# Attention heads: softplus and weight stages over 1280 columns at once instead of bank by bank

### What is the reference?

```python
z = jnp.einsum('bhqd,bhkd->bhqk', q_blk, k_pre) * (HEAD_DIM ** -0.5)
log_1m_beta = jnp.where(causal, jax.nn.log_sigmoid(-z), 0.0)
tail = lax.cumsum(log_1m_beta, axis=3, reverse=True) - log_1m_beta
a = jnp.where(causal, jnp.exp(jax.nn.log_sigmoid(z) + tail), 0.0)
return jnp.einsum('bhqk,bhkd->bhqd', a, v_pre)
```

### What does the change do?

The three exponentials, the three logarithms and the three roundings of softplus become one operation each over all 1280 columns; so do the three subtractions on VectorE. For the weights the rounding and the subtraction become one each. The absolute values, VectorE's max-and-add and the exponentials that give the weights stay by bank, as they read PSUM. Each merged operation waits for all three banks and raises its semaphore by 3.

```diff
                     act.activation(e, Z[b][:, 0:Z_W[b]], ACT.Abs).then_inc(absz, 1)
-                    act.wait_ge(absz, 3 * hd + b + 1)
-                    act.activation(e, e, ACT.Exp, scale=-1.0).then_inc(exp_z, 1)
-                    act.wait_ge(exp_z, 3 * hd + b + 1)
-                    act.activation(e, e, ACT.Ln, bias=1.0).then_inc(lnz, 1)
-                for b in range(3):
-                    c = slice(512 * b, 512 * b + Z_W[b])
-                    act.wait_ge(sp_full, 3 * hd + b + 1)
-                    act.activation(sp_r[0][:, c], spf[:, c], ACT.Copy).then_inc(sp_hi, 1)
+                act.wait_ge(absz, 3 * hd + 3)
+                act.activation(el, el, ACT.Exp, scale=-1.0).then_inc(exp_z, 3)
+                act.wait_ge(exp_z, 3 * hd + 3)
+                act.activation(el, el, ACT.Ln, bias=1.0).then_inc(lnz, 3)
+                act.wait_ge(sp_full, 3 * hd + 3)
+                act.activation(sp_r[0], spf, ACT.Copy).then_inc(sp_hi, 3)
...
                         act.activation(el[:, c], Z[b][:, 0:Z_W[b]], ACT.Exp).then_inc(a_exp, 1)
-                        act.wait_ge(a_exp, 3 * hd + b + 2)
-                        act.activation(sp_r[0][:, c], el[:, c], ACT.Copy).then_inc(a_hi, 1)
+                    act.wait_ge(a_exp, 3 * hd + 4)
+                    act.activation(sp_r[0], el, ACT.Copy).then_inc(a_hi, 3)
...
             def softplus_lo(hd):
-                for b in range(3):
-                    c = slice(512 * b, 512 * b + Z_W[b])
-                    dve.wait_ge(sp_hi, 3 * hd + b + 1)
-                    dve.tensor_tensor(sp_r[1][:, c], spf[:, c], plain(sp_r[0][:, c]), SUB).then_inc(sp_lo, 1)
+                dve.wait_ge(sp_hi, 3 * hd + 3)
+                dve.tensor_tensor(sp_r[1], spf, plain(sp_r[0]), SUB).then_inc(sp_lo, 3)
...
-                    for b in range(3):
-                        c = slice(512 * b, 512 * b + Z_W[b])
-                        dve.wait_ge(a_hi, 3 * hd + b + 1)
-                        dve.tensor_tensor(sp_r[1][:, c], el[:, c], plain(sp_r[0][:, c]), SUB).then_inc(a_lo, 1)
+                    dve.wait_ge(a_hi, 3 * hd + 3)
+                    dve.tensor_tensor(sp_r[1], el, plain(sp_r[0]), SUB).then_inc(a_lo, 3)
```

### What does the profiler show before the change?

One profiled execution on the slowest core, in us unless ns is written; L12 is line 12 of the kernel. 1 busy time (PEld: TensorE's weight loads), 2 busy tenths in 40 slices (PEclk: granted clock), 3 DMA queues, 4 the chain that ended last, 5 costly groups with the idle time before them and its releaser, 6 DMA issues.

```text
span 1100.4 us, 15349 instructions
## 1 busy us (share of the span) xinstructions
PE 1075.7 (98%) x5018; PEld 897.6 (82%) x5018; DVE 622.2 (57%) x1049; ACT 516.3 (47%) x942; POOL 9.2 (1%) x29
## 2 busy tenths in 40 slices
PE   9999999999999998999998999999999999999997
PEld 8888888888888787888887777888888888888786
DVE  4554445444222787797979879654445445433655
ACT  6433333333222547686868845433333334333546
POOL 1000000000020000000000000000000000000000
PEclk9999999999999998999999999999999999999999
DMA  5433333333333232232322122333333334444002
GB/s 173 115 96 95 95 96 94 102 100 96 95 95 96 68 96 52 76 76 70 79 59 56 56 74 70 104 96 95 96 99 90 105 115 135 152 134 143 1 20 77
DMA packets 102196, 100.24 MB, mean 91 GB/s; under 512 B 7600, under 2 KB 85744, under 8 KB 102160
## 3 DMA queue, kind: packets, MB, share of 16 engines
q1 hardware_dynamic: 102160, 99.77, 30.9%
HBM read 94.44 MB, written 2.10 MB: 88 GB/s over the span
## 4 chain that ended last, share of the span: by engine, by line
PE 85%; ACT 7%; DVE 5%; issue 3%; DVEq 0%; ACTq 0%; POOL 0%; POOLq 0%
PE bank L1379 26%; PE bank L1381 26%; PE bank L1380 26%; PE bank L1721 1%; ACT scratch L663 1%; PE bank L1706 1%; ACT scratch L661 1%; ACT big L649 1%; DVE w_r L906 1%; PE bank L1401 1%; ACT w_r L499 1%; ACT scratch L721 0%; ACT scratch L665 0%; ACT big L650 0%; PE bank L1739 0%
## 5 line engine op out<-in xcount | busy, mean ns | idle before, releaser
L906 DVE TENSOR_TENSOR w_r<-w_raw,w_r 128x512 fp32r<-128x512 f32 x332 | 225.7, 690 | 377.6 <-ACT w_r L499 377.3
L499 ACT ACTIVATE w_r<-w_raw 128x512 fp32r<-128x512 f32 x332 | 205.0, 629 | 407.7 <-PE bank L1381 402.2
L1379 PE MATMUL bank<-xg,w_r 128*128 128x512 f32 x890 | 350.0, 393 | 1.4 <-DVE xg L946 1.1
L1380 PE MATMUL bank<-xg,w_r 128*128 128x512 f32 x890 | 346.8, 390 | 0.0
L1381 PE MATMUL bank<-xg,w_r 128*128 128x512 f32 x890 | 346.7, 390 | 0.0
L1379 PEld LDWEIGHTS bank<-xg,w_r 128*128 128x128 f32 x890 | 167.4, 188 | 37.3 <-issue 2.5
L1381 PEld LDWEIGHTS bank<-xg,w_r 128*128 128x128 f32 x890 | 167.3, 188 | 35.0
L1380 PEld LDWEIGHTS bank<-xg,w_r 128*128 128x128 f32 x890 | 167.5, 188 | 34.4 <-issue 0.7
L1379 PE MATMUL bank<-big,w_r 128*128 (+1 forms) x416 | 163.6, 393 | 3.4 <-DVE big L1081 2.3
L1381 PE MATMUL bank<-big,w_r 128*128 (+1 forms) x416 | 162.4, 390 | 0.0
L1380 PE MATMUL bank<-big,w_r 128*128 (+1 forms) x416 | 162.4, 390 | 0.0
(11 more groups left out here) (177 smaller groups left out, 998.3 us busy)
## 6 DMA issues: line engine op xcount, KB each, us to landing
w_raw<-in_ffn_w_gate SPq DMA_DIRECT2D x88, 256.0 KB, 2.8
w_raw<-in_ffn_w_up SPq DMA_DIRECT2D x88, 256.0 KB, 2.8
w_raw<-in_ffn_w_down SPq DMA_DIRECT2D x88, 256.0 KB, 2.7
w_raw<-in_w_in SPq DMA_DIRECT2D x36, 256.0 KB, 3.0
scratch<-in_w_ple_gate SPq DMA_DIRECT2D x16, 256.0 KB, 3.2
w_raw<-in_w_in SPq DMA_DIRECT2D x24, 128.0 KB, 2.2
big<-big SPq DMA_DIRECT2D x24, 128.0 KB, 2.2
scratch<-in_x SPq DMA_DIRECT2D x4, 512.0 KB, 7.4
```

What stands on the lines that cost most here:

```text
L499: act.activation(w_slot(0, slot, 0, 4 * P), w_raw[:, slot, :], ACT.Copy).then_inc(w_hi, 1)
L906: dve.tensor_tensor(w_slot(1, slot, 0, 4 * P), w_raw[:, slot, :], plain(w_slot(0, slot, 0, 4 * P)), SUB).then_inc(w_lo, 1)
L1379: pe.matmul(dst, w_hi_ap, m_hi, start=start, stop=False, skip_group_check=True)
L1380: pe.matmul(dst, w_lo_ap, m_hi, start=False, stop=False, skip_group_check=True)
```

### How fast was the old version?

| what | value |
|---|---|
| time, median of 3 | 1102.9 us |
| profiled execution | 1102.16 us, span 1100.4 us |
| TensorE matmul busy | 1075.7 us (98%) |
| VectorE busy | 622.2 us (57%) |
| ScalarE busy | 516.3 us (47%) |
| chain that ended last | PE 85%, ACT 7%, DVE 5%, issue 3% |
| mixer heads | about 425 to 640 us of the span |

### Faster or slower?

Slower: a run takes 0.62% more time than it did.

The kernel after takes 1109.2 us (median of four runs, 1108.57 to 1109.69), against 1102.87 us before; the ratio is 1.0062, 95% interval 1.0049 to 1.0074. It is slower by about 6.3 us, while ScalarE and VectorE do less work. The ratio is not that of the medians, and the two can differ by some hundredths of a per cent.

The account below looks back on a forecast made before the run. TensorE (98% busy) bounds most of the kernel, but in every second head the path runs through the softplus. 7.5 us for softplus and 0.8 for weights make 8.3, less a little slack: 1110.4 us, range 1106.0 to 1113.5.

Parts of the forecast that it names:

- a chain through ScalarE and VectorE in every second head: Attention heads, from 477.53 us on: the waits run through the softplus, so a longer softplus is paid in full.
- TensorE's projection hides the longer stage in the others: Odd heads before the last: TensorE's projection covers the longer softplus, so nothing is added there.
- The length of the new stage: Softplus of a head, first absolute value to end of low parts: 8.6 us against 7.1, so 1.5 more.
- slack: A little taken off the 8.3 us sum of the terms, with no place in the kernel named.
- five heads at 1.5 us: Softplus of heads 0, 2, 4, 6 and the last, on the path: 5 x 1.5 = 7.5 us more.
- The weights: Merged rounding and subtraction of the weights: 4.3 us against 3.5 in the last head, about 0.8 more; even heads nothing.
- The way to the other side: Fixed parts saved free the even heads' queues: about 1.0 us off each of four tiles, 1099 us; faster by over 0.2% 4%.

### Why was the prediction right, and which terms were off?

The main cause of the 6.3 us is that ScalarE and VectorE no longer overlap in the softplus of the heads whose softplus lies on the path that the end waits for. With the softplus merged alone the kernel took 1109.72 us against 1102.63; with the weights merged alone, 1103.10. A head's softplus stage, from its first absolute value on ScalarE to the end of its last subtraction on VectorE, grew from 7.10 us to 8.71.

The prediction said that the end follows a chain through ScalarE and VectorE in every second head, although TensorE is 98% busy over the kernel, and that TensorE's projection hides the longer stage in the others. Both held. With the softplus merged only in heads 1, 3 and 5 the kernel took 1103.12 us, though each stage there grew by 1.4 us; merged only in heads 0, 2, 4 and 6 it took 1107.65. The busy share told nothing of this; the chain of waits did.

The length of the new stage was forecast as 8.6 us from durations at 512 and 256 columns, and measured as 8.71. Most of the growth comes from one place: the rounding on ScalarE (1.27 us) and the subtraction on VectorE (1.49 us) at the stage's end ran bank by bank past each other and now stand in line. Those two merged alone made the stage 1.23 us longer and the kernel 4.5 us slower. The exponential and the logarithm merged alone made the stage only 0.18 us longer. The time was 1102.30 us, no measurable difference, with 1.15 us more over the eight heads in the profile: ScalarE saves time of its own, and VectorE can catch up as long as the rounding is still done by bank.

The two halves together cost more than their sum. A part of this is the stage itself (1.61 us more against 1.23 + 0.18): each merge sets another stretch, as the last sum ends 5.75 us after the start instead of 5.37, and the two operations in line behind it take 2.96 us instead of 1.73. Over the eight heads the profiles show 7.95 us more with the whole softplus merged, 4.60 with rounding and subtraction, 1.15 with exponential and logarithm. Of the 2.2 us between, 1.28 lie between the first absolute value of head 6 and that of head 7: 1.62 us more with the whole softplus merged, 0.05 and 0.29 with the halves.

The sum of the prediction was 8.3 us, from which it took off about 0.8 for slack, 7.5 in all; the kernel lost 6.3. The term that was mis-sized is "five heads at 1.5 us", 7.5 us: the five heads lost 1.47, 1.28, 1.25, 0.46 and 1.84 us by it, 6.30 together. Head 7 lost more than forecast, as its stage grew from 7.10 to 8.94 us. Head 6 lost only 0.46, and the prediction had no step for the reason. Its longer softplus did reach TensorE in full, 1.77 us at the first of the eighteen matmuls of the output projection's first parts. But TensorE's granted clock, which in the kernel before was down at the start of these matmuls (5.63 us for all), was back at the full level when they came in the kernel after (4.28 us), and that gave back 1.35 us. The wait of 2.25 us for the low parts of v, which was gone after, did not absorb the delay, as it might seem: v's low parts stand behind the softplus on the same two engines and moved with it. With the softplus merged alone this wait was still there, 2.16 us long, and the head lost 1.62 us. So the 0.8 us taken off for slack had no reason that the runs bear out. That it brought the forecast nearer is luck: what head 6 gave back comes from the clock, as one profiled execution shows it. With the 0.73 us of the weights the stretches add up to 7.03 us; the heads began 0.51 us earlier in the profile of the kernel after, for which no run shows a reason, and 6.52 is left.

The weights were forecast to cost 0.8 us in the last head and nothing in the even ones. The last head lost 0.73 (its weights took 4.33 us, against 3.60 before). The prediction took 494.39 us for the end of VectorE's other work in head 2; that work ended at 493.8 and 494.39 lies within the subtractions, but the conclusion stands, as the merged rounding ends before 493.8 too. In the even heads the merged subtraction even gives back a little: with the weights merged alone the distance from head 2 to head 4 is 54.40 us against 54.58, because one subtraction of 1.48 us replaces three of 1.62 behind other VectorE work. The two nearly cancel, and the kernel with this part alone takes the time of the one before within the interval, 0.9995 to 1.0013.

The way to the other side, that fewer fixed parts would free the queues, did not happen although the saving is real: ScalarE 9.6 us and VectorE 4.1 us less busy. Neither engine is full, even where the heads run: between the softplus of head 2 and that of head 4 they are 70% and 77% busy after the change. The handovers between them decide. The Trainium skill says the same in "Perfetto Trace Analysis", section "Optimizing Scalar/DVE Operations": grouping into larger operations can help if the engine is saturated, and where Scalar or Vector aren't saturated but cause bubbles on other engines, "breaking up instructions may allow work to be completed sooner". The trace agrees: joining the operations made TensorE's waits for the softplus of heads 6 and 7 2.67 and 1.15 us long, where before it waited 1.06 us and not at all.

### What carries over to other kernels?

Between two engines that hand a tile back and forth, an operation cut in pieces can run beside the other engine's pieces, all but the last. Joining the pieces saves a fixed part per piece (here 9.6 us over 64 operations on ScalarE, 0.15 us each) and exposes the whole. What did harm here was joining two neighbours in the chain that sit on different engines, the rounding and the subtraction. Joining neighbours on the same engine, the exponential and the logarithm, lengthened the stage by 0.18 us, so it gained nothing either; joining where the consumer is busy with other work anyhow, as with the weights of the even heads, cost nothing. Keep pieces where the next step is on the other engine and the chain of waits passes through.

And before an idle time further down is counted as slack, ask what it waits for. If that stands behind the delayed work in the same queues, the wait moves along and absorbs nothing.

### What did the runs show of the hardware that was not expected?

TensorE's granted clock fell in the last tile, which holds heads 6 and 7, behind a wait, but not behind every wait of the same length. The windows of the kernel after (us; busy us and instructions of PE, PEld, DVE, ACT and POOL; granted clock; DMA share; GB/s), behind its wait of 2.67 us for the softplus of head 6, which ended at 598.90:

```profile
599.00:601.00 2.00, 2.00 (x7) 1.81 (x8) 2.00 (x4) 0.25 (x1) 0.00 (x0) 0.50 0.00 0
601.00:603.00 2.00, 2.00 (x10) 2.00 (x10) 0.42 (x3) 2.00 (x8) 0.00 (x0) 0.50 0.00 0
...
605.00:608.00 3.00, 3.00 (x14) 2.45 (x14) 2.96 (x7) 2.63 (x6) 0.00 (x0) 1.00 0.00 0
```

With the softplus alone merged, TensorE waited 2.65 us at the same place, ran on at the full clock, waited 2.16 us again at 605.19, and only then fell:

```profile
600.00:602.50 2.50, 2.50 (x20) 2.42 (x19) 2.17 (x5) 0.96 (x3) 0.00 (x0) 1.00 0.00 0
...
607.00:609.00 2.00, 2.00 (x6) 1.54 (x6) 2.00 (x5) 1.66 (x5) 0.00 (x0) 0.53 0.09 17
```

0.50 of the clock is the lower of its two levels, 1.2 GHz instead of 2.4. At that level the twenty matmuls of the cumulative sums took 5.38 us; at the full clock, with the softplus alone merged, 2.98. The Trainium skill, page "TensorE: Matmul & The Clock Gate", Part 1, tells of these two levels; the trace agrees with 0.50 and 1.00 in these windows.

What a fall costs depends on which matmuls it meets. The cumulative sums of head 6 have room behind them, since TensorE waits for v's low parts next; the eighteen matmuls of the output projection's first parts have none. The same head 6 in five kernels, from the rows of their profiles:

| kernel | softplus us | first absolute value to the eighteen matmuls us | cumulative sums us | eighteen matmuls us | first absolute value of head 6 to that of head 7 us |
|---|---|---|---|---|---|
| before | 7.10 | 12.81 | 2.98 | 5.63 | 21.56 |
| whole softplus merged | 8.71 | 14.26 | 2.98 | 5.80 | 23.18 |
| all merged (the change) | 8.71 | 14.58 | 5.38 | 4.28 | 21.99 |
| rounding and subtraction merged | 8.33 | 13.87 | 4.56 | 4.49 | 21.61 |
| softplus merged in heads 0, 2, 4 and 6 | 8.70 | 14.25 | 4.53 | 4.49 | 21.99 |

Where the slow stretch lay on the cumulative sums, the whole head took 1.2 us less than where it lay on the eighteen matmuls, with the same softplus. Two kernels can so differ by over a microsecond without a difference in their work. These are single profiled executions; how often the fall lies in the one place or the other was not measured, and what decides it stays open: the waits ahead of the cumulative sums were 1.06, 2.65, 2.67, 2.27 and 2.65 us in these kernels, in the order of the table.
